# One fused decoder step on one core: a convolution chained over channel blocks, its first projection loaded block by block, x loaded in quarters

## The diff under test

Groups 1 to 7 of pw1 are all loaded and multiplied block by block (value and gate of a block over four slots). A block's gate, product and window then follow one block at a time. VectorE runs one block's later taps alternating with the next block's first taps, all the way; TensorE takes 10 and 12 taps of the last two blocks; the last block's remaining 19 taps run as two chains that are added at the end. The layer norm's sums of all but the last block are made earlier, its root and reciprocal become one ScalarE function, four spare matmuls follow the sums, and the pairs of pw2's preparation are subtracted and scaled two pairs ahead. At the start x comes in four column quarters with a weight slot behind each, instead of two halves ahead of the weights. The gain that pw1 needs is transposed alone and first; the other vectors are transposed in the third unit of pw1's first group.

The core of the diff:

```diff
-    INVERSES = [None, 1, 2, None, 3, None, 4, None, 5]
+    INVERSES = [None, 1, None, None, 2, None, 3, None, 4]
     M_STEPS = 10
-    PE_TAPS = [18, 14]
-    LATE = 8
+    PE_TAPS = [10, 12]
+    GLU_AT = 10
...
+        def taps_of(c):
+
+            return W - (PE_TAPS[c - (C - 2)] if c >= C - 2 else 0)
+
+        def taps_ahead(c):
+
+            return taps_of(c) if c == C - 2 else (taps_of(c) + 1) // 2 if c < C - 2 else 0
+
+        def tap_block(c):
+
+            rest = [(c, j) for j in range(taps_ahead(c), taps_of(c))] if c >= 0 else []
+            ahead = [(c + 1, j) for j in range(taps_ahead(c + 1))] if c + 1 < C else []
+            both = min(len(rest), len(ahead))
+            order = [tap for two in zip(rest, ahead) for tap in two] + rest[both:] + ahead[both:]
+            return order
+
+        tap_no = {}
+        for c_ in range(-1, C):
+            for tap in tap_block(c_):
+                tap_no[tap] = len(tap_no) + 2
+
         def conv_done(c):
 
-            return (c // 2) * (2 * W) + (2 * W + 1 if c % 2 else 2 * W + 1 - LATE)
-
-        def tap_order():
-
-            pairs = [(j, i) for j in range(W - LATE) for i in range(2)]
-            return pairs + [(j, i) for i in range(2) for j in range(W - LATE, W)]
+            return tap_no[(c, taps_of(c) - 1)]
...
-        def tail_weights(j, slot):
+        def chunk_weights(g, j, slot):
 
             quads = raw[:, slot, :, :].rearrange("p k (r n) -> p (k r) n", r=2)
             w = conv_w_pw1[0].rearrange("(k p) n -> p k n", p=P)[:, 4 * (j % 4):4 * (j % 4) + 4, :]
-            col = (C - 2 + j // 4) * P
-            yield quads[:, :, 0:P], w[:, :, col:col + P]
-            yield quads[:, :, P:2 * P], w[:, :, D + col:D + col + P]
+            yield quads[:, :, 0:P], w[:, :, bass.ds(g * (2 * P) + j // 4 * P, P)]
+            yield quads[:, :, P:2 * P], w[:, :, bass.ds(g * (2 * P) + (D + j // 4 * P), P)]
...
-            for k in range(2):
-                cols = slice(k * D // 2, (k + 1) * D // 2)
+            def load_x(k):
+                cols = slice(k * D // 4, (k + 1) * D // 4)
                 for t in range(2):
                     sp.dma_start(x_rows[:, t, cols], x_prompt[0, t * P:(t + 1) * P, cols]).then_inc(x_in[k], 16)
...
+                        if p.name == "pw1" and j < 4:
+                            load_x(j)
...
-                act.dma_start(vrows[r:r + n, k, :], src).then_inc(vec_in, 16)
+                act.dma_start(vrows[r:r + n, k, :], src).then_inc(vec_in if k or r else gain_in, 16)
...
+            def glu(c):
+
+                act.wait_ge(*glu_read(c - 2))
+                act.wait_ge(units_used, c * 4 + 4)
+                s.activation(tB[:, c % 2, :], PS[:, bank_of(c // 2) + 2 * (c % 2) + 1, 0:T], ACT.Sigmoid,
+                             bias=vec("b_pw1", C + c)).then_inc(glu_sig, 1)
 
...
+            glu_first()
+            lay_window(0)
+            lay_window(1)
+            for c in range(2, C):
+                glu(c)
+                lay_window(c)
+                if c == C - 1:
+                    for j in range(2):
+                        split(p, 0, j, p.unit0 + j)
+                conv_square(c - 2)
+                if c == C - 6:
                     lay_diags()
...
-            s.activation(warm[:, 0:1], eps[:, 0:1], ACT.Sqrt)
+            s.activation(warm[:, 0:1], eps[:, 0:1], ACT.Abs_reciprocal_sqrt)
...
-            s.activation(root[:, :], root[:, :], ACT.Sqrt, bias=eps[:, 1:2]).then_inc(stat_root, 1)
+            s.activation(rp[:, :], root[:, :], ACT.Abs_reciprocal_sqrt, bias=eps[:, 1:2]).then_inc(stat_root, 1)
...
-                before[k + 1] = before[k + 1] + [lambda k=k: u_copy(k)]
+                before[k + 4] = before[k + 4] + [lambda k=k: u_copy(k)]
...
+            def glu_out(c):
...
+            def conv_tap(c, j):
+
+                chains = 2 if c == C - 1 else 1
+                out = acc[:, :] if j % chains else branch[:, c, :]
+                u = u_win[:, c % WSLOTS, j * LANES:j * LANES + T]
                 if j == 0:
                     dve.wait_ge(u_laid, c + 1)
-                    v.tensor_scalar(out, u, vec("w_dw", c), vec("b_dw", c), ALU.mult, ALU.add).then_inc(tail_step, 1)
+                    v.tensor_scalar(out, u, vec("w_dw", c), vec("b_dw", c), ALU.mult, ALU.add).then_inc(conv_step, 1)
+                elif j < chains:
+                    v.tensor_scalar(out, u, vec("w_dw", c + j * C), None, ALU.mult).then_inc(conv_step, 1)
                 else:
-                    dve.wait_ge(tail_step, i * (W - PE_TAPS[0]) + j)
+                    dve.wait_ge(conv_step, tap_no[(c, j - chains)])
                     v.scalar_tensor_tensor(out=out, in0=u, scalar=vec("w_dw", c + j * C), in1=out, op0=ALU.mult,
-                                           op1=ALU.add).then_inc(tail_step, 1)
-
-            def tail_join(i):
...
+                                           op1=ALU.add).then_inc(conv_step, 1)
+
+            def conv_block(c):
+
+                order = tap_block(c)
+                for n, (chunk, j) in enumerate(order):
+                    if 0 <= c < C - 2 and n == len(order) - GLU_AT:
+                        glu_out(c + 2)
+                    conv_tap(chunk, j)
...
+            def last_join():
+
+                c = C - 1
+                dve.wait_ge(conv_step, conv_done(c))
+                v.tensor_tensor(branch[:, c, :], branch[:, c, :], acc[:, :], ALU.add).then_inc(tail_step, 1)
+                dve.wait_ge(tail_mm, 2)
+                dve.wait_ge(tail_step, 1)
+                v.tensor_tensor(branch[:, c, :], branch[:, c, :], PS[:, 1, 0:T], ALU.add).then_inc(tail_out, 1)
...
+            glu_in_part(0, 0)
+            for c in range(2):
+                glu_out(c)
+            for c in range(-1, C - 2):
+                conv_block(c)
+            conv_block(C - 2)
+            tail_join()
+            conv_block(C - 1)
+            last_join()
...
             less_mean(0)
-            inverse(2, rp)
-            before = preps("pw2", then=[lambda: clear_acc()])
-            before[0] = [lambda: prep_front_part("pw2", 0), lambda: split(p, 0, 1, p.unit0 + 1),
-                         lambda: prep_front_part("pw2", 1), lambda: prep_back_part("pw2", 0),
-                         lambda: split(p, 0, 2, p.unit0 + 2)]
+            less_mean(1)
+            dve.wait_ge(stat_root, ROOTS[2])
+            before = {0: [lambda: prep_front_part("pw2", 0), lambda: prep_front_part("pw2", 1), lambda: prep_front_part("pw2", 2),
+                          lambda: prep_back_part("pw2", 0), lambda: split(p, 0, 2, p.unit0 + 2)]}
+            for j in range(1, C // 2):
+                before[j] = [lambda j=j: prep_front_part("pw2", j + 2)] if j + 2 < C // 2 else []
+                before[j].append(lambda j=j: prep_back_part("pw2", j))
+            before[C // 2] = [lambda: clear_acc()]
...
+            pe.wait_ge(gain_in, 16)
+            turn(PS[:, 0, 0:2 * C], vrows[0:2 * C, 0, :], ident[0:2 * C, 0:2 * C]).then_inc(vec_turned, 1)
             for c in range(4):
                 x_turn(c)
-            pe.wait_ge(vec_in, 16 * len(vec_dmas))
-            for k in range(2):
-                ins = turn(PS[:, 0, k * P:k * P + vec_rows[k]], vrows[0:vec_rows[k], k, :], ident[0:vec_rows[k], 0:vec_rows[k]])
-            ins.then_inc(vec_turned, 1)
+
+            def vec_turn():
+
+                pe.wait_ge(vec_in, 16 * (len(vec_dmas) - 1))
+                pe.wait_ge(gain_in, 16)
...
-            for j in range(3):
-                before[j] = [lambda c=c: x_turn(c) for c in range(4 * j + 4, 4 * j + 8)] + before[j]
-            before[1].insert(0, wdw_turn)
+            for j in range(1, 4):
+                before[j] = [lambda c=c: x_turn(c) for c in range(4 * j, 4 * j + 4)] + before[j]
+            before[2] += [vec_turn, wdw_turn]
...
+            def chunk_group(g, first=False):
+
+                for j in range(p.units):
+                    slot, i = j % SLOTS, j // 4
+                    if j % 4 == 0 and not first:
+                        pe.wait_ge(banks_read if i else even_glu, g - 1)
+                    if first and i == 0:
+                        pe.wait_ge(x_normed, 2 * j + 2)
+                    pe.wait_ge(raw_in[slot], landed(p, g * 2 + i, slot))
+                    quads = raw[:, slot, :, :].rearrange("p k (r n) -> p (k r) n", r=2)
+                    for m in range(2):
+                        for kk in range(4):
+                            k = 4 * (j % 4) + kk
+                            out = PS[:, bank_of(g) + 2 * i + m, 0:T]
+                            ins = mm(out, quads[:, kk, m * P:(m + 1) * P], xg[:, k, :], start=k == 0, stop=k == C - 1,
+                                     skip_group_check=True)
+                        if j == p.units - 1 and m == 0:
+                            ins.then_inc(bank_done, BANKS - 1)
+                    ins.then_inc(units_used, 1)
+
+            chunk_group(1, first=True)
```

(177 more changed lines are left out.)

6 lines of the change are left out of this document (2 added, 4 removed).

## The computation

```python
def conv_mixer(x, past_u, w_pw1, b_pw1, w_dw, b_dw, ln_g, ln_b, w_pw2, b_pw2):
    a, g = jnp.split(_dense(x, w_pw1) + b_pw1, 2, axis=-1)
    u = a * jax.nn.sigmoid(g)
    u_full = jnp.concatenate([past_u.astype(u.dtype), u], axis=1)
    y = lax.conv_general_dilated(u_full, w_dw[:, None, :], ..., feature_group_count=D_MODEL) + b_dw
    y = jax.nn.silu(layer_norm(y, ln_g, ln_b))
    out = _dense(y, w_pw2) + b_pw2
    return out, u_full[:, -CONV_STATE:]
```

## Baseline

| what | value |
|---|---|
| time, median of 3 runs (lowest to highest) | 2955.47 us (2954.4 to 2955.62) |
| the profiled execution: its time, its span | 2952.76 us, 2951.3 us |
| PE, PEld busy | 2884.9 us (98%), 2737.8 us (93%) |
| DVE, ACT busy | 1521.7 us (52%), 1087.5 us (37%) |
| stretch 0 to 20 us: PE busy | 10.06 us |
| stretch 300 to 320 us: PE, DVE busy | 20.00 us, 19.21 us |
| stretch 320 to 340 us: PE, DVE busy; PE clock | 11.49 us, 16.50 us; 0.83 |
| stretch 340 to 360 us: PE, DVE, ACT busy; PE clock | 13.33 us, 14.62 us, 15.44 us; 0.83 |
| stretch 360 to 380 us: PE, DVE, ACT busy | 15.13 us, 13.97 us, 14.67 us |
| stretch 400 to 420 us: PE busy | 20.00 us, 138 instructions |

### Profiler output for the unedited kernel

One profiled execution on the slowest core, in us unless ns is written; L12 is line 12 of the kernel. 1 busy time (PEld: TensorE's weight loads), 2 busy tenths in 40 slices (PEclk: granted clock), 3 DMA queues, 4 the chain that ended last, 5 costly groups with the idle time before them and its releaser, 6 DMA issues.

```text
span 2951.3 us, 49147 instructions
## 1 busy us (share of the span) xinstructions
PE 2884.9 (98%) x18479; PEld 2737.8 (93%) x18479; DVE 1521.7 (52%) x2014; ACT 1087.5 (37%) x1327; POOL 84.6 (3%) x128
## 2 busy tenths in 40 slices
PE   8999799999999999999989999999999999999998
PEld 5777699999999999999789999999999999999997
DVE  2999847544433344444745554547444433444444
ACT  3223444333333333333444343345333333333333
POOL 3111000000000000000000000000000000000000
PEclk9999999999999999999999999999999999999999
DMA  6334244444444444444345554444444444444442
GB/s 183 124 124 122 76 149 129 150 149 146 151 150 149 149 146 151 149 150 149 92 139 172 176 174 159 136 149 128 151 149 149 150 150 149 149 148 150 149 150 93
DMA packets 375109, 424.91 MB, mean 144 GB/s; under 512 B 27186, under 2 KB 302370, under 8 KB 374658
## 3 DMA queue, kind: packets, MB, share of 16 engines
q1 hardware_dynamic: 367776, 399.61, 42.8%
q0 software_dynamic: 6288, 23.79, 2.8%
q10 hardware_dynamic: 960, 0.38, 0.1%
HBM read 410.80 MB, written 14.32 MB: 144 GB/s over the span
## 4 chain that ended last, share of the span: by engine, by line
PE 93%; DVE 4%; issue 1%; ACT 1%; DMA 0%; SPq 0%; ACTq 0%; DVEq 0%; POOL 0%; POOLq 0%
PE PS L1546 27%; PE PS L1548 27%; PE PS L1547 27%; PE PS L1544 8%; DVE branch L1097 1%; PE PS L1585 1%; PE PS L1843 1%; PE PS L1818 1%; DVE branch L1125 1%; PE PS L1832 1%; ACT sq L747 0%; DVE branch L1178 0%; DVE x L1181 0%; PE PS L1781 0%; PE PS L1645 0%
## 5 line engine op out<-in xcount | busy, mean ns | idle before, releaser
L967 DVE TENSOR_TENSOR lo<-raw,hi 128x1024 fp32r<-128x1024 f32 x688 | 841.9, 1225 | 1134.8 <-ACT hi L588 1134.5
L1546 PE MATMUL PS<-xh,hi 128*128 128x320 f32 x4096 | 1274.4, 311 | 27.1 <-issue 14.0
L1547 PE MATMUL PS<-xl,hi 128*128 128x320 f32 x4096 | 1267.6, 309 | 0.0
L1548 PE MATMUL PS<-xh,lo 128*128 128x320 f32 x4096 | 1267.5, 309 | 0.0
L588 ACT ACTIVATE hi<-raw 128x1024 fp32r<-128x1024 f32 x688 | 725.9, 1057 | 1172.8 <-PE PS L1548 1169.4
L1546 PEld LDWEIGHTS PS<-xh,hi 128*128 128x128 f32 x4096 | 770.8, 188 | 43.0 <-issue 29.2
L1547 PEld LDWEIGHTS PS<-xl,hi 128*128 128x128 f32 x4096 | 771.0, 188 | 0.0
L1548 PEld LDWEIGHTS PS<-xh,lo 128*128 128x128 f32 x4096 | 770.8, 188 | 0.0
L1548 PE MATMUL PS<-hh,lo 128*128 128x320 f32 x1408 | 435.1, 309 | 0.0
L1546 PE MATMUL PS<-hh,hi 128*128 128x320 f32 x1408 | 435.1, 309 | 0.0
L1547 PE MATMUL PS<-hl,hi 128*128 128x320 f32 x1408 | 435.1, 309 | 0.0
(11 more groups left out here) (288 smaller groups left out, 1226.6 us busy)
## 6 DMA issues: line engine op xcount, KB each, us to landing
raw<-in_ffn_w_gate SPq DMA_DIRECT2D x352, 256.0 KB, 2.9
raw<-in_ffn_w_up SPq DMA_DIRECT2D x352, 256.0 KB, 3.0
raw<-in_ffn_w_down SPq DMA_DIRECT2D x352, 256.0 KB, 3.2
raw<-in_conv_w_pw SPq DMA_DIRECT2D x192, 256.0 KB, 2.9
raw<-in_mlstm_w_v SPq DMA_DIRECT2D x64, 256.0 KB, 3.2
raw<-in_mlstm_w_out SPq DMA_DIRECT2D x64, 256.0 KB, 3.2
raw<-in_mlstm_w_q SPq DMA_DIRECT2D x64, 128.0 KB, 2.2
raw<-in_mlstm_w_k SPq DMA_DIRECT2D x64, 128.0 KB, 2.3
```

The lines of the kernel that those rows point to most:

```text
L967: v.tensor_tensor(lo[:, slot, :, :], raw[:, slot, :, :], hi[:, slot, :, :].bitcast(F32), ALU.subtract).then_inc(lo_done, 1)
L1546: mm(out, hi[:, slot, kk, cols], rhs_hi[:, k, :], start=begin, stop=False, skip_group_check=True)
L1547: mm(out, hi[:, slot, kk, cols], rhs_lo[:, k, :], start=False, stop=False, skip_group_check=True)
L1548: ins = mm(out, lo[:, slot, kk, cols], rhs_hi[:, k, :], start=False, stop=end, skip_group_check=True)
```

## A guess before measuring

The prediction took TensorE to bound nearly all of the kernel, the change acting where it does not. Gains of 3 + 9 + 4.5 + 7 = 23.5 us, all on the path, gave 2932 us, range 2924 to 2942 us.

## On the chip

Faster: a run takes 0.7% less time than it did.

The changed kernel took 2933.76 us (median of 4 runs, 2933.39 to 2934.41) beside 2955.55 us for the kernel before: a ratio of 0.993, with a 95% interval from 0.9918 to 0.9941, or 21.8 us less. Its profiled execution took 2933.63 us with a span of 2932.1 us.

A forecast was written before the change was run, and what follows sets the result against it.

The forecast's parts named there:

- The convolution's term: End of pw1 to the last joins: alternating taps at 0.475 us instead of 0.584 us, fewer left for VectorE; 9 us gained.
- The opening's term: Kernel start: a quarter of x arrives 2 to 3 us earlier and the vectors leave the path; 3 us gained.
- The layer norm's term: Norm after the convolution: 2.5 us from the end of the sums, 2 us from the reciprocal; 4.5 us gained.
- The preparation's term: Preparation of pw2: fronts two pairs ahead leave each engine about 3.7 us a pair; up to 10 us, 7 taken.
- The old circle of 5.03 us: Preparation of pw2: a pair returns every 5.03 us between ScalarE and VectorE, while TensorE's unit needs 3.5 us.
- The strongest way to a slower kernel: Block-wise weights arrive slower than TensorE's 4.3 us a unit; 39 us over 56 units, 2971 us; chance of slower 0.03.

## Looking back

### Why the prediction was right, and where its terms were off

The prediction was a time of 2932 us, in a range of 2924 to 2942 us; 2933.76 us was measured. It summed four terms, all taken to lie on the path: 3 us from the opening, 9 us from the convolution, 4.5 us from the layer norm and 7 us from the preparation of pw2, 23.5 us together. The traces show 3.75, 9.98, 3.04 and 3.98 us, 20.75 us together. All four stages did become shorter. The first two terms were sized well, the third was too large, and the fourth missed a second limit behind the one that it removed. That the sum came so near is in part luck: the first two terms were 1.7 us too small and the last two 4.5 us too large.

**The main cause is that VectorE has less left to do when TensorE ends pw1.** Before, 42 taps followed the last gate product and the layer norm's sums over the last blocks started 27.28 us after the end of pw1; after, it is 29 taps and 17.30 us, although VectorE took ten taps back from TensorE. This needs both the block-wise arrival and the alternating taps. With groups 1 to 6 of pw1 loaded and multiplied by pairs of blocks again, the last join came 15.5 us later and the kernel took 2947.4 us. With block-wise loading kept but each block's taps as one chain, a block cost VectorE 19.40 us against the 17.2 us in which TensorE delivers one, the sums started 42 us later, and the kernel took 2974.1 us, slower than before. With either one missing, the sums started later than in the kernel before (at 333.76 and 360.07 us against 331.96 us). Both runs keep the new share of taps, 10 and 12 on TensorE; what that share is worth by itself was not tried. Block-wise arrival lets VectorE start a block early; taps that alternate all the way, at 0.46 us instead of 0.585 us, let it keep up.

**The convolution's term, 9 us predicted, 9.98 us measured.** From the last gate product to the sums 8.75 us were gained (25.08 against 16.33 us). The other 1.23 us I had not counted: before, that product stood behind 50 taps in VectorE's order and came 2.20 us after pw1's end; now it comes 0.97 us after it.

**The opening's term, 3 us predicted, 3.75 us measured, on the path as claimed.** With the old opening put back alone the kernel took 2937.0 us, 3.2 us more; the sums behind the last join came 3.9 us later.

**The layer norm's term, 4.5 us predicted, 3.04 us measured.** It had two parts. The first, 2.5 us because two of the four sums and a lowered clock leave the end of the sums, gave 1.47 us: the sums themselves became short, but the mean starts 2.13 us after them instead of 3.60 us, because VectorE now makes two low parts of weights (2.35 us) ahead of it. The second, 2 us for the reciprocal that leaves VectorE, gave 1.57 us: from the mean to pw2's first product it takes 7.34 us instead of 8.91 us. That path now runs over ScalarE, which loads a function table for 1.28 us behind the new root (before, that load ran beside VectorE's reciprocal) and then makes the first pair; VectorE, which has subtracted and scaled a third pair meanwhile, waits 0.20 us for it. With one low part moved from ahead of the mean to a place behind the scaling of two pairs, the mean came 1.00 us after the start of the sums, but the stage to pw2's first product shrank only from 9.47 to 9.18 us, since VectorE was now 0.9 us behind ScalarE there.

**The preparation's term, 7 us predicted, 3.98 us measured.** The claim was that with fronts two pairs ahead a pair would cost each engine its own work, 3.7 us. The old circle of 5.03 us was rightly read: with fronts one pair ahead again it was back, at 5.02 us, and the kernel took 2937.1 us. But a second circle stood behind it. ScalarE and VectorE split the weights of unit j+3 (a unit is one slot of weights) ahead of pair j+1, and that split waits for the slot that TensorE frees with unit j-1, so two pairs took 8.59 us, 4.3 us each. With the next pair put ahead of the split, the stage from the sums behind the last join to those behind pw2 took 4.5 us less, TensorE was full from 340 us on, and the kernel took 2929.2 us. So the step that failed was to take the engines' own work as the pace once the old circle was broken.

The strongest way to a slower kernel, weights in half as long runs that arrive too slowly, did not show: pw1's products still follow one another at 0.538 us, 223.96 us for the 416 of the chain's longest piece.

### What to carry to other kernels

Where a stage's end is set by an engine that follows TensorE, count the work left on that engine when TensorE delivers the last piece, and make both the order of arrival and the rate of the follower serve it: here, with either one alone, the stage ended later than before the change. When a circle between engines is broken, look for the next one before claiming the engines' own work as the new pace; an in-order engine that waits for a slot holds everything behind it. An operation that is moved from one place on an engine's line to another, ahead of the same goal, may gain little: 0.3 us of a low part's 1.1 us here.

### What the runs showed of the hardware

VectorE's multiply-adds over 320 columns follow one another every 0.46 us when two chains alternate, and every 0.585 us when each waits for the one just before it. When they alternate they overlap (each lasts 0.55 us); in a single chain each starts only after the one before has ended (0.56 us). The Trainium skill (VectorE: DVE Perf Modes, section "The DRAIN you can't avoid") says that the next operation starts only when the pipe is empty, earlier if it is not held, and that semaphores between chained copies cost nothing extra in its measurement. Here an operation that waits for the one just before it does come 0.12 us later; the traces decide: with single chains throughout, the convolution's sums started 42 us later. Whether the semaphore or the dependence behind it costs this time was not tried apart.

In the changed kernel four spare products and 16 transposes follow the sums, and then TensorE stands idle for 4.2 us. Still the first products of pw2 start 0.266 us apart, at a granted clock of 0.50 (1.2 GHz) from 327.7 to 333 us, and 0.147 us apart at 1.00 (2.4 GHz) from then on; over 320 to 340 us the granted clock is 0.83, as it was before the change. With pairs of blocks in pw1 again TensorE was idle for 2.55 us at this place, and its first products ran at 1.00 at once; with each block's taps as one chain it was idle for 2.77 us, and the clock fell 0.4 us after its first product (0.58 over 369.5 to 372 us). The sums themselves, which TensorE reaches after 1.0 us of idling in the changed kernel, run at 1.00 there (318.2 to 319.4 us): their first four instructions take 1.2 us. Before, after 6.5 us of idling, they ran at 0.50 (332 to 334 us) and took 2.3 us. Whether the spare products do anything was not tried alone.
